# Gate-up pairs of the first feed-forward stage as seven block products, and the modulation's sums shared between VectorE and GpSimd

## The diff under test

Stage f1 takes the form of f2: 6 plain pairs, then 16 pairs of seven block products. Each stage now does six chunks of the modulation. Two of them stay with VectorE and lie in the plain part (chunks 0 and 1 in f1, 6 and 7 in f2). Four go to GpSimd and lie in the seven-product part, one part of a chunk behind each pair; GpSimd does a scaling into a scratch row and a sum for each of the two rows of a part. GpSimd's sums use the space of the norm's two rows, whose loads therefore move behind them. The additional places for split weights of f1's down product lie where the seven-product part has its buffers, so they come free only with its last product.

```diff
-def vector_ada_step(b, a, i, q, accs):
+def vector_ada_step(b, a, i, q, acc, over):
...
+def gpsimd_ada_step(b, a, i, q, acc, tmp, over):
+
+    gp, w = b.nc.gpsimd, b.w(("ada", i, q))
+    gp.wait_ge(*b.loaded(("ada", i, q)))
+    if q == 0:
...
+        gp.tensor_scalar(acc, w[:, 0, :], b.cond[:, 0:1], None, MUL).then_inc(*a.pool.up())
+    for k in range(0 if q else 1, 2):
+        gp.tensor_scalar(tmp, w[:, k, :], b.cond[:, 2 * q + k:2 * q + k + 1], None, MUL).then_inc(*a.pool.up())
+        gp.wait_ge(*a.pool.now())
+        x = gp.tensor_tensor(acc, acc, tmp, ADD)
+        x.then_inc(*(a.pool.up("acc", i, q) if k else a.pool.up()))
+        gp.wait_ge(*a.pool.now())
...
+PLAIN = 3
...
-        self.order = [(what, j) for i in range(plain) for what in range(2) for j in (2 * i, 2 * i + 1)]
-        self.plain, self.seven = 2 * plain, None
-        if plain < 11:
-            self.seven = Seven(b, Area(b, self.end), self.g, f"{tag}s", copies)
+        self.order = [(what, j) for i in range(PLAIN) for what in range(2) for j in (2 * i, 2 * i + 1)]
+        self.plain = 2 * PLAIN
+        self.seven = Seven(b, Area(b, self.end), self.g, f"{tag}s", copies)
...
     for j in range(s.plain, 22):
         seven_units(b, s.seven, (s.pre + "_w_gate", s.pre + "_w_up"), j * 128, 2816 + j * 128)
+        p = j - s.plain
+        if p < 4 * len(s.late):
+            ada_chunk(b, s.ada, s.late[p // 4], p % 4)
...
         tensor_seven(b, s.seven, p, {"p": g.act.at("silu", s.plain + p), "q": g.dve.at(tag, "c11", p),
                                      "r": g.dve.at(tag, "c12", p)})
+        i = s.late_columns(p)
+        if i is not None:
+            tensor_ada_columns(b, s.ada, i, s.acc[i])
...
 def gpsimd_ffn(b, s, ready):
     gp, g = b.nc.gpsimd, s.g
-    for i, what in enumerate("gb"):
-        gp.dma_start(s.G[:, i, :], b.io[f"{s.norm}_{what}"].partition_broadcast(128)).then_inc(
-            b.load_sem(f"{s.norm}{what}"), 16)
...
+    for i in s.late:
+        for q in range(4):
+            gpsimd_ada_step(b, s.ada, i, q, s.acc[i], s.product, s.over[i])
+    gp.wait_ge(*s.ada.g.pe.at("columns", s.late[-1]))
+    for i, what in enumerate("gb"):
+        gp.dma_start(s.G[:, i, :], b.io[f"{s.norm}_{what}"].partition_broadcast(128)).then_inc(
+            b.load_sem(f"{s.norm}{what}"), 16)
...
-        self.f1 = Ffn(b, self.ada, "f1", "ffn1", "ln1", 0)
+        self.f1 = Ffn(b, self.ada, "f1", "ffn1", "ln1", [0, 1], [2, 3, 4, 5])
...
-        self.f2 = Ffn(b, self.ada, "f2", "ffn2", "ln3", 11, 3)
+        self.f2 = Ffn(b, self.ada, "f2", "ffn2", "ln3", [6, 7], [8, 9, 10, 11])
...
-            self.f1.down.place(b, 2, self.f1.end + 2 * SLOT * i)
+            self.f1.down.place(b, 2, self.f1.end + 2 * SLOT * i, lambda: [self.f1.g.pe.at("f1s", 4, 15)])
```

More of the change, by code:

```diff
@@ L937, in __init__, with acc @@
         self.g = Group(b, "ada")
+        self.pool, self.late = None, []
+    def acc(self, i, q):
+        return (self.pool if i in self.late else self.g.dve).at("acc", i, q)
 def ada_chunk(b, a, i, q):
-    if i < 12:
-        b.chunk(("ada", i, q), "ada_w_3", down_rows(2, 2 * q), [(i * 512, 512)], lambda: a.g.dve.at("acc", i, q))
+    b.chunk(("ada", i, q), "ada_w_3", down_rows(2, 2 * q), [(i * 512, 512)], lambda: a.acc(i, q))
 def scalar_ada_cond(b, a):
@@ L948, in scalar_ada_cond @@
     b.nc.scalar.activation(b.cond, b.colt[:, n:n + 8], ACT.Silu).then_inc(*a.g.act.up("cond"))
-def vector_ada_step(b, a, i, q, accs):
[L953 to L956, removed]
+def vector_ada_step(b, a, i, q, acc, over):
+    dv, w = b.nc.vector, b.w(("ada", i, q))
     dv.wait_ge(*b.loaded(("ada", i, q)))
@@ L959, in vector_ada_step @@
         dv.wait_ge(*a.g.act.at("cond"))
-        if i > 1:
-            dv.wait_ge(*a.g.pe.at("columns", i - 2))
+        if over is not None:
+            dv.wait_ge(*a.g.pe.at("columns", over))
         dv.tensor_scalar(acc, w[:, 0, :], b.cond[:, 0:1], None, MUL).then_inc(*a.g.dve.up())
@@ L966, in vector_ada_step, with tensor_ada_columns @@
         x.then_inc(*(a.g.dve.up("acc", i, q) if k else a.g.dve.up()))
[L969 to L972, removed]
+def gpsimd_ada_step(b, a, i, q, acc, tmp, over):
+    gp, w = b.nc.gpsimd, b.w(("ada", i, q))
+    gp.wait_ge(*b.loaded(("ada", i, q)))
+    if q == 0:
+        gp.wait_ge(*a.g.act.at("cond"))
+        if over is not None:
+            gp.wait_ge(*a.g.pe.at("columns", over))
+        gp.tensor_scalar(acc, w[:, 0, :], b.cond[:, 0:1], None, MUL).then_inc(*a.pool.up())
[5 more added lines that the diff above has]
+        gp.wait_ge(*a.pool.now())
+def tensor_ada_columns(b, a, i, acc):
+    pe = b.nc.tensor
     bank = b.bank(("ada", i), a.g.dve.at("mod", i))
@@ L975, in tensor_ada_columns @@
         pe.wait_ge(*e)
-    pe.wait_ge(*a.g.dve.at("acc", i, 3))
+    pe.wait_ge(*a.acc(i, 3))
     for j in range(4):
@@ L983, in vector_ada_columns @@
 def vector_ada_columns(b, a, i):
-    if not 0 <= i < 12:
-        return
     dv, n = b.nc.vector, b.colat["ada_b_3"] + 4 * i
@@ L1063, in x_turned, with __init__ @@
     return lambda t: [s.g.dve.at("turned", s.tag, t, k0) for k0 in (0, 4)]
+PLAIN = 3
 class Ffn:
-    def __init__(self, b, ada, tag, pre, norm, ada_from, plain=11):
-        self.tag, self.pre, self.norm, self.ada, self.ada_from = tag, pre, norm, ada, ada_from
+    def __init__(self, b, ada, tag, pre, norm, early, late):
+        self.tag, self.pre, self.norm, self.ada, self.early, self.late = tag, pre, norm, ada, early, late
+        ada.late += late
         self.g = Group(b, tag)
@@ L1076, in __init__, with early_steps, early_columns, late_columns @@
         copies = a.take(f"{tag}_ada", 1024)
-        self.acc = [copies[:, 0:512], copies[:, 512:1024]]
         self.G = a.take(f"{tag}_norm", 2, 1024)
+        self.acc = {i: copies[:, 512 * (n % 2):512 * (n % 2) + 512] for n, i in enumerate(early)}
+        self.acc.update({i: self.G[:, 0, 512 * (n % 2):512 * (n % 2) + 512] for n, i in enumerate(late)})
+        self.over = {i: x[n - 2] if n > 1 else None for x in (early, late) for n, i in enumerate(x)}
+        self.product = self.G[:, 1, 0:512]
         self.down = Down(b, a, f"{tag}d", 22, lambda k: self.hid[:, k, :])
         self.end = a.at
-        self.order = [(what, j) for i in range(plain) for what in range(2) for j in (2 * i, 2 * i + 1)]
-        self.plain, self.seven = 2 * plain, None
-        if plain < 11:
-            self.seven = Seven(b, Area(b, self.end), self.g, f"{tag}s", copies)
+        self.order = [(what, j) for i in range(PLAIN) for what in range(2) for j in (2 * i, 2 * i + 1)]
+        self.plain = 2 * PLAIN
+        self.seven = Seven(b, Area(b, self.end), self.g, f"{tag}s", copies)
         self.turn = XTurn(self.g, f"{tag}x")
+    def early_steps(self, m):
+        return [(self.early[m // 4], m % 4)] if 0 <= m < 4 * len(self.early) else []
+    def early_columns(self, m):
+        return {7: self.early[:1], 11: self.early[1:]}.get(m, [])
+    def late_columns(self, p):
+        return self.late[(p - 5) // 4] if p in (5, 9, 13) else None
 def ffn_units(b, s, before=None):
     s.first = FIRST if before else NU
+    last = len(s.order) - 1
     for m, (what, j) in enumerate(s.order):
@@ L1093, in ffn_units @@
                lambda m=m: s.g.pe.at(s.tag, m))
-        for q in (m - 1,) if 0 < m < 43 else (42, 43) if m == 43 else ():
-            ada_chunk(b, s.ada, s.ada_from + q // 4, q % 4)
+        for q in (m - 1, m) if m == last else (m - 1,):
+            for step in s.early_steps(q):
+                ada_chunk(b, s.ada, *step)
         if before and m == FIRST - 1:
@@ L1099, in ffn_units @@
         seven_units(b, s.seven, (s.pre + "_w_gate", s.pre + "_w_up"), j * 128, 2816 + j * 128)
+        p = j - s.plain
+        if p < 4 * len(s.late):
+            ada_chunk(b, s.ada, s.late[p // 4], p % 4)
     down_units(b, s.g, s.down, s.pre + "_w_down")
-    if s.seven:
-        s.down.added.append(s.seven.added)
+    s.down.added.append(s.seven.added)
 def ffn_emptied(s, m):
@@ L1122, in tensor_ffn @@
         tensor_tile(b, g, (tag, m), [(tag, m)], 0, b.x, bank.ap)
-        if m % 4 == 3 and m > 3:
-            tensor_ada_columns(b, s.ada, s.ada_from + m // 4 - 1, s.acc)
+        for i in s.early_columns(m):
+            tensor_ada_columns(b, s.ada, i, s.acc[i])
     for p in range(22 - s.plain):
@@ L1136, in scalar_ffn @@
     ac, g, last = b.nc.scalar, s.g, len(s.order) - 1
-    tokens = scalar_seven_tokens(b, s.seven) if s.seven else None
+    tokens = scalar_seven_tokens(b, s.seven)
     for m, (what, j) in enumerate(s.order):
[L1139 to L1142, removed]
+        scalar_ahead(b, (s.tag, m), min(AHEAD, last - m))
+        if m >= last - 1:
             scalar_seven_start(b, s.seven, m == last)
@@ L1148, in scalar_ffn @@
             ac.activation(s.gate[j % 3], b.bk[s.tag, m], ACT.Silu).then_inc(*g.act.up("silu", j))
-        if s.seven and m >= 3:
+        if m >= 3:
             next(tokens, None)
-    if s.seven:
```

(40 more changed lines are left out.)

## The program it belongs to

```python
def swiglu(x, w_gate, w_up, w_down):          # 1024 -> 2816 -> 1024
    return (jax.nn.silu(x @ w_gate) * (x @ w_up)) @ w_down

# first block: stage f1, the mixer, stage f2
x = layer_norm(DEEPNORM_ALPHA * x + FFN_RES_WEIGHT * swiglu(x, ffn1...), ln1_g, ln1_b)
...
x = layer_norm(DEEPNORM_ALPHA * x + FFN_RES_WEIGHT * swiglu(x, ffn2...), ln3_g, ln3_b)

# third block: the modulation, 1024 -> 6144, of one row c
cond = jax.nn.silu(c)
mod = (cond @ ada_w[l] + ada_b[l])[:, None, :]
```

## The kernel as it stood

| what | value |
|---|---|
| time, median of 3 runs | 3454.5 us (3451.12 to 3454.76) |
| profiled execution: time, span of its trace | 3452.42 us, 3451.2 us |
| busy over the span: PE, DVE, ACT, POOL | 98%, 61%, 43%, 10% |
| f2's seven-product part, 1185 to 1342 us: PE, DVE, ACT, POOL busy | 157.00, 136.03, 88.22, 0.00 us |
| f1's plain part, 80 to 120 us: PE, DVE, ACT, POOL busy | 40.00, 20.35, 9.60, 0.00 us |
| one modulation step of VectorE (L965), mean of 84 | 778 ns |
| POOL's scaling of X beside f1 and f2 (L1245), 128x1024, mean; its sum of 128x512 (L2027), mean | 2913 ns; 1245 ns |
| DVE's subtraction of 128x1024 (L443) at 36.25 us, beside POOL's scaling | 1.22 us |
| a load of the ring (ring<-in_W), 512 KB, issue to landing | median 3.5 us |

### One profiled run, no edit

How to read it: one execution, slowest core, us unless ns; L and a number is a source line. 1 busy time by engine, 2 the same in 40 slices (tenths; PEclk the granted TensorE clock), 3 DMA queues, 4 the chain that set the end, 5 groups by cost and what they waited for, 6 DMA issues and landing times. The chain is left out here.

```text
span 3451.2 us, 45725 instructions
## 1 busy us (share of the span) xinstructions
PE 3381.5 (98%) x17532; PEld 2837.8 (82%) x17532; DVE 2106.2 (61%) x3344; ACT 1495.7 (43%) x2717; POOL 334.4 (10%) x374
## 2 busy tenths in 40 slices
PE   8999999999999999999999999999999999999999
PEld 7887888886777899887887788887787888888887
DVE  5456565678546787763344576667476577672266
ACT  3225344345443355546223363346255243452354
POOL 1000200003000100023010100000000104222100
PEclk9999999999999999999999999999999999999999
DMA  6556421220224334620322243245411320143365
GB/s 242 189 184 213 144 68 56 85 87 25 91 93 158 116 105 155 199 79 13 110 81 87 68 135 99 96 165 165 121 38 31 115 91 26 38 141 98 105 201 165
DMA packets 107974, 386.30 MB, mean 112 GB/s; under 512 B 12060, under 2 KB 14764, under 8 KB 107504
## 3 DMA queue, kind: packets, MB, share of 16 engines
q1 hardware_dynamic: 101088, 364.86, 32.2%
q0 software_dynamic: 4528, 16.43, 1.6%
q10 hardware_dynamic: 2144, 2.10, 0.2%
HBM read 379.13 MB, written 4.21 MB: 111 GB/s over the span
## 5 line engine op out<-in xcount | busy, mean ns | idle before, releaser
L443 DVE TENSOR_TENSOR w_low<-ring,w_high 128x1024 fp32r<-128x1024 f32 (+2 forms) x519 | 650.8, 1256 | 701.7 <-ACT w_high L431 693.9
L467 PE MATMUL bank<-x_low,w_high 128*128 128x512 f32 (+1 forms) x2144 | 828.8, 390 | 16.4 <-DVE w_low L443 10.1
L467 PE MATMUL bank<-x_high,w_low 128*128 128x512 f32 (+1 forms) x2144 | 814.9, 384 | 0.0
L431 ACT ACTIVATE w_high<-ring 128x1024 fp32r<-128x1024 f32 (+2 forms) x519 | 538.0, 1038 | 592.3 <-PE bank L467 243.1
L467 PE MATMUL bank<-x_high,w_high 128*128 128x512 f32 (+1 forms) x2144 | 528.4, 384 | 0.0
L467 PEld LDWEIGHTS bank<-x_low,w_high 128*128 128x128 f32 x2144 | 404.7, 189 | 96.0 <-issue 16.1
L467 PEld LDWEIGHTS bank<-x_high,w_low 128*128 128x128 f32 x2144 | 405.0, 189 | 74.9 <-issue 3.6
L467 PEld LDWEIGHTS bank<-x_high,w_high 128*128 128x128 f32 x2144 | 388.1, 189 | 77.2 <-issue 4.8
L737 PE MATMUL bank<-w_low,x_high 128*128 128x512 f32 (+1 forms) x384 | 145.5, 379 | 2.5 <-ACT z_z L2076 1.5
L739 PE MATMUL bank<-w_high,x_high 128*128 128x512 f32 (+1 forms) x384 | 143.5, 374 | 0.0
L738 PE MATMUL bank<-w_high,x_low 128*128 128x512 f32 (+1 forms) x384 | 143.5, 374 | 0.0
(11 more groups left out here) (746 smaller groups left out, 6917.8 us busy)
## 6 DMA issues: line engine op xcount, KB each, us to landing
ring<-in_W SPq DMA_DIRECT2D x686, 512.0 KB, 3.5
X<-in_x POOLq DMA_DIRECT2D x1, 2048.0 KB, 10.9
x_spill<-X POOLq DMA_DIRECT2D x1, 2048.0 KB, 8.3
X<-x_spill POOLq DMA_DIRECT2D x4, 512.0 KB, 3.6
ring<-in_W SPq DMA_DIRECT2D x4, 432.0 KB, 3.2
out<-X SPq DMA_DIRECT2D x3, 512.0 KB, 5.0
const<-in_consts POOLq DMA_DIRECT2D x1, 1133.0 KB, 10.6
f_hid<-in_xT ACTq DMA_DIRECT2D x4, 256.0 KB, 8.1
```

The costliest lines, as they stand in the source:

```text
L431: ac.activation(b.UH[u.place][:, 0:u.K * u.n], u.src(), ACT.Copy).then_inc(*b.split.act.up("high", i))
L443: dv.tensor_tensor(b.UL[u.place][:, 0:n], u.src(), b.UH[u.place][:, 0:n].bitcast(F32), SUB).then_inc(*b.split.dve.up("low", i))
L467: i = pe.matmul(out, w[:, k, c], v, start=n == 0 and q == 0, stop=last and q == 3 * K - 1)
```

## On the chip

The edit hardly moved the run time (+0.47%).

The changed kernel takes 3470.74 us in the median (3464.64 to 3476.31, 5 runs) against 3454.5 us before (3451.12 to 3457.02, 5 runs): ratio 1.0047, interval 1.0036 to 1.0058. It is slower, by 0.5%. Its profiled execution took 3464.64 us, with a span of 3463.4 us; the granted clock is 0.998 of full speed in both traces.

The account below looks back on a forecast made before the run. The prediction took TensorE to set the time where the change acts. From 3454.5 us it took off 17.9 us for the first stage's new form and added 4.5 us for VectorE slowed beside GpSimd: 3441 us, range 3434 to 3455.

Parts of the forecast that it names:

- the loss of VectorE beside GpSimd: Seven-product pairs of both stages: VectorE's work runs longer beside GpSimd, 0.1 to 0.2 us in each of 32 pairs, some 4.5 us.
- the late load: Ring, three loads per seven-product pair through four slots: VectorE late by about 0.6 us a pair, absorbed by its 0.83 us wait.
- GpSimd keeps up: Seven-product pairs: GpSimd's two scalings and two sums take some 5.4 us a pair, so it does not fall behind.
- The form itself: First stage: sixteen pairs change from plain to seven-product form, 10.88 to 9.76 us each, so 17.9 us leave the path.
- The column products: Modulation: its twelve column products stay twelve and only move, so nothing was added for them.
- The strongest way to the other side: Both stages: GpSimd slows all VectorE work by a fifth, about 10.9 us a pair, time 3472 us; slower was given 0.13.

## Looking back

### Why the prediction was wrong

The prediction was 3441 us, faster; the kernel took 3470.7 us, slower than the 3454.5 us of before.

**The main cause.** GpSimd's two-operand sums keep VectorE's two-operand instructions waiting, and VectorE then sets the pair (the seven block products of a gate and an up tile) in both stages. In the second stage VectorE's busy time rose from 8.57 to 10.14 us a pair with the same work, and the pair from 9.90 to 11.01 us. With all of GpSimd's scalings and sums kept, but on rows already in SBUF and without the late loads, the kernel still took 3459.8 us; with scalings in place of its sums it took 3435.4 us. So 24.4 us hang on the sums alone.

**The term that was mis-sized.** The prediction put the loss of VectorE beside GpSimd at 0.1 to 0.2 us a pair, 4.5 us in all, from two modulation steps that were 0.70 us longer beside GpSimd and a subtraction that was not. Both rows stood beside a scaling. Nearly half of the new operations are sums, and no row of VectorE beside a sum was looked at. With GpSimd's work and no late loads, a two-operand instruction that began during a sum was 0.96 us longer on average, and one during a scaling 0.10 us: 63 us in some 30 pairs, about 2 us a pair. That is ten times the estimate or more, and more than the 1.3 us that VectorE had free in a pair (9.90 less 8.57 us).

**The free time was there once.** The prediction let VectorE's one wait of 0.83 us a pair take up the late load, and put nothing on the path for it. By itself that came close: with the late loads kept and GpSimd's operations cut to 4 columns, VectorE waited 0.87 us a pair for loads in the second stage (13.0 us in 15 pairs), and the kernel took 3436.0 us, 3.4 us more than with nothing late. But the delays by the sums had used up that time. On top of GpSimd's scalings and sums the loads cost 10.9 us (3470.7 against 3459.8 us).

**GpSimd keeps up, but takes longer than was put down.** Its part of a pair was put at 5.4 us. Its scalings took 2.05 us and its sums 1.63 us on average, 7.4 us in all. Each part of the modulation's weights holds one of the four slots of the ring, through which all weights come, as long. What that can do shows best with scalings in place of the sums and the loads kept. VectorE was then little disturbed (8.76 us busy a pair in the second stage), yet the kernel took 3452.2 us: four scalings took 9.0 us in the first stage, and the queue of the loads waited for GpSimd for 25.7 us in the second. The same scalings without loads gave 3435.4 us. In the changed kernel itself that wait was 6.7 us in the second stage, so how much of the 10.9 us above is the slot's was not separated.

**What held.** The form itself is worth about what was forecast: 17.9 us were expected, and with no late modulation the kernel took 3432.5 us, 20.8 us less than the kernel before beside it; in the spans it is 18.9 us. The column products, to which the prediction gave nothing, only moved: without late work the first stage is 22.6 us shorter and the second 3.9 us longer. The strongest way to the other side was named at 3472 us, by all VectorE work slowed by a fifth, and that is nearly what came, in part by luck. VectorE's busy time did rise by a fifth. But a fifth on 8.5 us gives 10.2 us a pair and not the 10.9 us that this way used; the measured pair came to 11.01 us with a wait for the ring of 0.63 us on average, which it did not name. And not all of the work is slowed: instructions with an operand in PSUM kept their length (0.00 us longer in 57 cases).

The Trainium skill, page "SBUF — State Buffer", section "Who interferes with whom", says that a VectorE instruction with two SBUF inputs contends with a GpSimd instruction that reads SBUF, and that one with at most one SBUF input outside the two-port modes does not contend with GpSimd. The same page's section "Summary: rules for kernel authors" says that of two such instructions the second to issue fully blocks until the first finishes. The traces agree for the sums (0.96 us) and for operands in PSUM (0.00 us). They differ for scalings, which read SBUF too: VectorE lost 0.10 us beside one on average, and at most 0.38 us in that run; here the measurement decides.

### What to carry to other kernels

Before work is moved to GpSimd, ask what VectorE runs at the same time. Here two-operand work from SBUF on both engines did not run side by side (0.96 us lost for each such start), and the free time of VectorE, not that of GpSimd, decided whether the work fitted. Read the price from a row with the same kinds of operands on both sides; a scaling was no stand-in for a sum. And count slack once: a wait that absorbs a late load is gone for anything else, and a slower reader holds its buffer longer.

### What the runs showed of the hardware that was not expected

The meeting is not symmetrical. GpSimd's sums hold VectorE's two-operand instructions that begin during them nearly to the sum's end (one of 1.22 us ended 1.07 us after the sum did). Its scalings hold them by 0.10 us and are themselves stretched: with scalings in place of sums and the loads kept, one line's took 2.42 us in the mean, while two that ran with VectorE idle took 1.57 us each. Why a scaling lets VectorE in was not settled; scalings and sums differ here in the number of SBUF operands, and in their operation.
